# A mixer and cross-attention kernel whose opening gets four extra products and a first weight tile split in quarters

### What is the reference?

```python
def rms_norm(x, g):
    x32 = x.astype(jnp.float32)
    y = x32 * lax.rsqrt(jnp.mean(x32 * x32, axis=-1, keepdims=True) + RMS_EPS)
    return (y * g.astype(jnp.float32)).astype(x.dtype)
...
h = rms_norm(x, norm_mix[l])          # x: 1024 x 1024
p = h @ w_in[l]
p_a, p_b, p_c, p_d = jnp.split(p, splits, axis=-1)
...                                   # rwkv7, conformer, hgrn2, stick-breaking
y = jnp.concatenate([y_a, y_b, y_c, y_d], axis=-1).astype(x.dtype)
x = x + y @ w_out[l]
hx = rms_norm(x, norm_xattn[l])
mn = rms_norm(mem, norm_mem[l])
x = x + memory_cross_attention(hx, mn, xattn_wq[l], xattn_wk[l], xattn_wv[l], xattn_wo[l])
return rms_norm(x, norm_final)
```

### What does the change do?

Four things change. TensorE starts with four products of the block of ones with itself (128 by 128 by 512, plain float32) into a bank that is first used later; the block is now set first by VectorE. The load of the first half weight tile goes out ahead of that of `w_xw`. The two halves of the first weight tile are split by GpSimd in two pieces each (two channel tiles per piece), and TensorE and the load queue wait for them by a new count. In `OPENING`, step a0 moves ahead of step x1.

```diff
--- before.py
+++ after.py
@@ -36,6 +36,7 @@
 KK_SCALE = 2.0 ** 16
 LOOSE_SLOTS = 3
 SPLIT_SLOTS = 3
+WARM = 4
 
 
 C_R, C_K, C_V, C_XW, C_RG = 0, 256, 512, 768, 832
@@ -60,7 +61,7 @@
 FIRST_TILES = (("rw", 0, "k"), ("rw", 1, "k"), ("s", 0, "k"))
 XW = ("xw",)
 
-OPENING = "x0 x1 a0 a1 x2 a2 b0 x3 b1 b2 x4 b3 a3 c0 a4 x5 x6 a5 c1 c2 c3 x7 b4 b5 S c4 b6 a6 c5 c6 c7 b7 a7"
+OPENING = "x0 a0 x1 a1 x2 a2 b0 x3 b1 b2 x4 b3 a3 c0 a4 x5 x6 a5 c1 c2 c3 x7 b4 b5 S c4 b6 a6 c5 c6 c7 b7 a7"
 EXP_SET = "natural_log_exp_and_others"
 SIG_SET = "sigmoid_and_others"
 TILE_ORDER = (
@@ -506,6 +507,10 @@
                 return (len(split_kinds) + mem_parts.index((kind, part))) % SPLIT_SLOTS
             return split_kinds.index(kind) % SPLIT_SLOTS
 
+        def splits_of(half):
+
+            return half + 1 + min(half + 1, 2)
+
         def raw_slot(kind, part=0):
             return loose_kinds.index((kind, part)) % LOOSE_SLOTS
 
@@ -757,15 +762,16 @@
                 src = source(kind)
                 j = 2 * split_kinds.index(kind) + q
                 if j >= 2:
-                    sp.wait_ge(sem("w_split"), j - 1)
+                    sp.wait_ge(sem("w_split"), splits_of(j - 2))
                 sp.dma_start(wraw[:, q], src[:, 4 * q:4 * q + 4]).then_inc(sem(f"w_loaded{q}"), 16)
 
             sp.dma_start(chn[:], chan).then_inc(sem("chan_loaded"), 16)
             load_x(0)
-            sp.dma_start(B[:, X_WXW, 0:HALF], w_xw).then_inc(sem("xw_loaded"), 16)
             for n, kind in enumerate(FIRST_TILES):
                 for q in range(2):
                     load_raw(kind, q)
+                    if n == q == 0:
+                        sp.dma_start(B[:, X_WXW, 0:HALF], w_xw).then_inc(sem("xw_loaded"), 16)
                     load_x(2 * n + q + 1)
             load_x(KT - 1)
             sp.dma_start(fcst[:], fconst).then_inc(sem("consts_loaded"), 16)
@@ -828,14 +834,21 @@
                     pool.wait_ge(sem(f"w_loaded{q}"), 16 * (b + 1))
                     if b >= SPLIT_SLOTS:
                         tile_done(pool, split_kinds[b - SPLIT_SLOTS])
-                    hi, lo = (w[:, b % SPLIT_SLOTS, 4 * q:4 * q + 4, :] for w in (whi, wlo))
-                    done(pool, nc.gpsimd.tensor_scalar(hi, wraw[:, q], 1.0, 1.0, ALU.mult, ALU.mult), "w_hi")
-                    done(pool, nc.gpsimd.tensor_tensor(lo, wraw[:, q], hi.bitcast(F32), ALU.subtract), "w_split")
+                    parts = 1 if b else 2
+                    for part in range(parts):
+                        of = slice(part * 4 // parts, (part + 1) * 4 // parts)
+                        hi, lo = (w[:, b % SPLIT_SLOTS, 4 * q + of.start:4 * q + of.stop, :] for w in (whi, wlo))
+                        done(pool, nc.gpsimd.tensor_scalar(hi, wraw[:, q, of], 1.0, 1.0, ALU.mult, ALU.mult), "w_hi")
+                        done(pool, nc.gpsimd.tensor_tensor(lo, wraw[:, q, of], hi.bitcast(F32), ALU.subtract), "w_split")
 
         @block.tensor
         def _(pe):
             mm, tr = nc.tensor.matmul, nc.tensor.transpose
             heads = [slice(0, HD), slice(HD, P)]
+
+            pe.wait_ge(sem("ones_set"), 1)
+            for _ in range(WARM):
+                mm(last[:, :], B[:, X_ONES, 0:P], B[:, X_ONES, 0:P].unsqueeze(1).broadcast_to([P, 4, P]), start=True, stop=True)
 
             def xwp(k):
 
@@ -898,7 +911,9 @@
                     ring.pe_open(pe, key)
                 bank = ring.bank(key)
                 if h == 0 and k % 4 == 0:
-                    pe.wait_ge(sem("w_split"), 2 * n + k // 4 + 1)
+                    pe.wait_ge(sem("w_split"), splits_of(2 * n + k // 4) - (n == 0))
+                elif h == n == 0 and k % 2 == 0:
+                    pe.wait_ge(sem("w_split"), splits_of(k // 4))
                 wh, wl = whi[:, n % SPLIT_SLOTS, k, :], wlo[:, n % SPLIT_SLOTS, k, :]
                 mm(bank, wh, act_hi[:, k, cols], start=k == 0, stop=False)
                 mm(bank, wh, act_lo[:, k, cols], start=False, stop=False)
@@ -1675,11 +1690,11 @@
 
             ADD, SUB, MUL, MAX, MIN = ALU.add, ALU.subtract, ALU.mult, ALU.max, ALU.min
 
+            ok(V.memset(B[:, X_ONES, 0:P], 1.0 / D), "ones_set")
             for n_, e_ in enumerate(EPS):
                 ok(V.memset(der[:, DER["eps"] + n_:DER["eps"] + n_ + 1], e_),
                    "eps_set" if n_ == len(EPS) - 1 else "dve_step")
 
-            ok(V.memset(B[:, X_ONES, 0:P], 1.0 / D))
             ok(V.memset(raw[0:HD, HALF:HALF + 1], 0.0))
             dve.wait_ge(sem("chan_loaded"), 16)
             dve.wait_ge(sem("xw_loaded"), 16)
```

### What does the profiler show before the change?

One profiled execution on the slowest core, in us unless ns is written; L12 is line 12 of the kernel. 1 busy time (PEld: TensorE's weight loads), 2 busy tenths in 40 slices (PEclk: granted clock), 3 DMA queues, 4 the chain that ended last, 5 costly groups with the idle time before them and its releaser, 6 DMA issues.

```text
span 452.7 us, 11137 instructions; the slowest of 8 cores (448.6 to 452.7 us)
## 1 busy us (share of the span) xinstructions
PE 410.6 (91%) x4666; PEld 320.5 (71%) x4666; DVE 273.1 (60%) x509; ACT 198.7 (44%) x351; POOL 57.0 (13%) x55
## 2 busy tenths in 40 slices
PE   1999999998989899899999999798559999999994
PEld 0566776867778777668987878665349988489951
DVE  2894588988983435333886767756597876311202
ACT  3750415558584223005854426313588565231312
POOL 2940042030003600211004000000000000000000
PEclk9999998999999999999999999989669999999999
DMA  7694040400043600304600001001943585991001
GB/s 196 185 249 172 1 122 19 140 1 0 1 141 122 186 26 3 96 1 132 195 2 3 3 4 50 3 1 18 321 173 96 189 277 162 293 352 77 1 0 46
DMA packets 13009, 45.95 MB, mean 102 GB/s; under 512 B 1568, under 2 KB 1696, under 8 KB 11424
## 3 DMA queue, kind: packets, MB, share of 16 engines
q1 hardware_dynamic: 12960, 45.25, 31.9%
HBM read 44.72 MB, written 0.52 MB: 100 GB/s over the span
## 4 chain that ended last, share of the span: by engine, by line
PE 73%; DVE 12%; ACT 9%; issue 3%; DMA 2%; SPq 0%; DVEq 0%; ACTq 0%
PE bank L903 9%; PE bank L905 7%; PE bank L904 7%; PE units L931 6%; PE bank L919 6%; ACT A L1363 5%; PE units L1329 3%; PE units L1247 3%; PE bank L879 3%; PE bank L931 2%; DVE A L1667 2%; PE bank L880 2%; PE bank L881 2%; DMA A<-in_x 2%; PE units L848 2%
## 5 line engine op out<-in xcount | busy, mean ns | idle before, releaser
L903 PE MATMUL bank<-act_hi,whi 128*128 128x512 f32 x168 | 75.7, 451 | 0.3 <-DVE yT L1794 0.3
L905 PE MATMUL bank<-act_hi,wlo 128*128 128x512 f32 x168 | 67.8, 404 | 0.0
L904 PE MATMUL bank<-act_lo,whi 128*128 128x512 f32 x168 | 67.6, 402 | 0.0
L1363 ACT ACTIVATE A<-A 128x64 f32<-128x64 f32 (+4 forms) x78 | 46.6, 598 | 36.1 <-DVE A L1667 22.4
L931 PE MATMUL units<-A 64*64 64x64 f32 x1536 | 42.6, 221 | 5.9 <-issue 3.1
L931 PEld LDWEIGHTS units<-A 64*64 64x64 f32 x1536 | 37.6, 134 | 13.5 <-issue 12.4
L919 PE MATMUL bank<-h_own,loose 128*128 128x128 f32 (+1 forms) x288 | 41.2, 288 | 2.3 <-issue 2.3
L903 PEld LDWEIGHTS bank<-act_hi,whi 128*128 128x128 f32 x168 | 32.7, 194 | 14.2 <-issue 5.3
L832 POOL TENSOR_SCALAR whi<-wraw 128x512 fp32r<-128x512 f32 x24 | 18.8, 782 | 188.5 <-PE bank L905 105.3
L919 PEld LDWEIGHTS bank<-h_own,loose 128*128 128x128 f32 x288 | 36.7, 191 | 4.1 <-issue 3.0
L905 PEld LDWEIGHTS bank<-act_hi,wlo 128*128 128x128 f32 x168 | 32.5, 194 | 7.6
(11 more groups left out here) (291 smaller groups left out, 779.6 us busy)
## 6 DMA issues: line engine op xcount, KB each, us to landing
loose<-in_w_tiles SPq DMA_DIRECT2D x34, 512.0 KB, 4.6
wraw<-in_w_tiles SPq DMA_DIRECT2D x24, 256.0 KB, 4.7
A<-in_x SPq DMA_DIRECT2D x8, 512.0 KB, 6.2
w_out_sb<-in_w_out SPq DMA_DIRECT2D x4, 1024.0 KB, 13.7
wq_sb<-in_wq SPq DMA_DIRECT2D x4, 1024.0 KB, 13.1
wo_sb<-in_wo SPq DMA_DIRECT2D x4, 1024.0 KB, 21.7
vals<-in_mem SPq DMA_DIRECT2D x2, 512.0 KB, 6.4
x<-in_own SPq DMA_DIRECT2D x1, 512.0 KB, 7.1
```

What stands on the lines that cost most here:

```text
L903: mm(bank, wh, act_hi[:, k, cols], start=k == 0, stop=False)
L904: mm(bank, wh, act_lo[:, k, cols], start=False, stop=False)
L905: ins = mm(bank, wl, act_hi[:, k, cols], start=False, stop=k == KT - 1)
L1363: return nc.scalar.activation(out, in_, func, **kw)
```

### How fast was the old version?

| what | value |
|---|---|
| median of three runs | 456.22 us |
| the profiled execution's own time | 454.49 us |
| its span on the slowest core (core 1) | 452.7 us |
| spans of the eight cores | 448.6 to 452.7 us |
| TensorE matmul busy | 410.6 us, 91% of the span |
| VectorE / ScalarE / GpSimd busy | 60% / 44% / 13% |
| TensorE in the chain that ended last | 73% |
| first TensorE product starts at | 8.67 us |
| TensorE idle before the second x step | 0.66 us |

### Faster or slower?

The edit cost 0.51% of the run time.

The changed kernel is slower. Over 15 runs of each, its median is 458.37 us against 454.91 us. The ratio to the kernel before is 1.0051, with a 95% interval of 1.003 to 1.0072: about 2.3 us of 455.

What follows compares the result with a forecast made beforehand. TensorE was taken as the limit, full from 25 us, with VectorE's chain nearly as full. A 1.6 us earlier fourth x step, counted as about 1.5 us on average with small changes behind, gave 454.7 us, range 452.5 to 457.0.

Steps and rivals of the forecast that it cites:

- TensorE is full from 25 us on: Opening: TensorE is busy 5.00 of 5.00 us from 25 us, so earlier gains should reach the end unless VectorE interferes.
- The added products: Opening, before real work: four products taking 4.3 to 8.6 us from near 1.1 us cost nothing, perhaps raise the clock.
- a falling clock: Idle stretch before 10.0 us: if TensorE's clock falls again there, little of the raised clock is left.
- The later small weights: Opening loads: `w_xw` lands near 9.3 us instead of 7.93, its scaling done at 10.0, first `act_lo` at 11.3.
- The first products with the second weight tile (b0): Opening: third a step waits for `act_lo` until 17.66 us; fourth x step then starts near 20.4 instead of 22.07.
- The size of the gain, 1.6 us: Opening: fourth x step starts 1.6 us earlier, all that VectorE's chain permits; about 1.5 us counted on average.
- The way in which it could end slower: Opening: clock falls, later `w_xw` pushes the first two x and a steps to 19.2 us instead of 18.1, giving 457.3.

### Why was the prediction wrong?

The forecast was 454.7 us, at most 457.0, a gain of about 1.5 us; the changed kernel took 458.37 us and became slower. The main cause of the 2.3 us (ratio 1.0051, 1.003 to 1.0072) is the split of the first weight tile in four pieces on GpSimd. It delayed the split of the second tile, and TensorE waited for that: 2.01 us on average over the cores, where before the wait was 0.14. With the pieces alone put into the kernel before, the ratio was 1.0086 (1.0057 to 1.0114). With the pieces alone taken out of the changed kernel it was 1.0016 (0.9993 to 1.0039), and with the four added products taken out too it was 0.9994 (0.9971 to 1.0017).

- TensorE is full from 25 us on, so what it gains before that should reach the end: right, but it works for a loss as well. The changed kernel starts x3, TensorE's fourth step on the input tiles, 2.1 us later than before (22.93 against 20.83, means of the eight cores), the first product with the core's own rows 2.1 us later (59.39 against 57.27), and ends 2.3 us later.
- The added products end before real work is there, and may leave the clock raised: right, but it hardly lasted. They ran from 1.05 to 6.97 us on the slowest core, mostly at the lower level (their weight loads are 0.85 us apart up to 5.48 us), so together they took 5.92 us, inside the 4.3 to 8.6 forecast. The x step after them took 1.08 us instead of 1.97 on seven of eight cores. But from 10 to 15 us the mean granted clock was only 0.66 to 0.74 on five cores, and the slowest core ran all six products of a0, the first channel tile with the first weight tile, 0.43 us apart, as before the change. The forecast had them at the upper level, 1.3 us for the six; it named a falling clock as a risk only for the idle stretch before the first x step. No gain could be seen: with the products and without pieces the ratio to the kernel before was 1.0016, without either 0.9994. A clock that stays raised was not tested.
- The later small weights: their direction was right. On the mean of the cores VectorE's scaling of them starts at 8.90 us instead of 7.67 (on the slowest core at 9.78, where 9.3 had been forecast as their landing), the first `act_lo` ends at 11.16 instead of 9.79. With load order and step order alone changed the time was the same, ratio 0.9994.
- The first products with the second weight tile (b0) follow right behind a2, the third channel tile with the first weight tile, so that x3 starts near 20.4 us instead of 22.07: this is the step that failed. The sum followed the loads, VectorE and TensorE, but took it that the second tile's weights would be ready, as they had been at 18.80 us on the core read; with b0 forecast for about 19.0 that left 0.2 us to spare. It had no term for GpSimd at all, although the diff gives this engine eight operations for the first tile where it had four. On the slowest core the first tile's split now runs from 9.07 to 18.24 us, before from 9.30 to 15.03, and the second tile's first half is ready at 22.00; x3 started at 23.71.
- The size of the gain, 1.6 us, was also read too high. It came from the core that was slowest in the profile before, where the third `act_lo` ends at 17.66 us and six products of 0.23 us behind it would start the second tile at 19.0 instead of 20.60. The same sum from the means of the eight cores gives 17.28 plus 1.38, so 18.7 instead of 19.34, a gain of 0.7 us. So more than half of the gain was that core's own. With the pieces out, the second tile started at 19.81: the third `act_lo` was ready only at 17.99, and on four cores TensorE was late by itself after a first x step of 1.72 to 1.98 us.
- The way in which it could end slower was put down to a clock that falls and small weights that come late, at 457.3 us. The outcome was slower, but not by this way. The clock did fall, behind the first x step, on five cores. But without the products and with the late small weights that step ran at the lower pace on all eight cores (1.97 or 1.98 us), followed by two to six products of a0 at 0.43 us, and yet the ratio was 0.9994.

Why four pieces cost 3.3 us of GpSimd (from start to end 6.05 us before, 9.35 now, means of the cores) is seen where its rows stand against VectorE's. On the slowest core of the changed kernel `act_lo` ran on VectorE from 10.87, 13.34 and 16.35 us, each time for 1.30 us; the low part that GpSimd had begun 0.31 us later ended 0.59 us after VectorE did, each time (12.76, 15.23, 18.24). It took 1.58 us where it takes 0.72 alone. Before the change a low part of 512 columns, beside `act_lo` and then the sum of squares, took 2.13 us on core 1 (from 16.67 to 18.80) where it takes 1.29 alone. So half the columns cost three quarters of the time: the halved operation met VectorE as often as the whole one did, and four pieces met it about twice as often. An estimate from the durations that the operations have where VectorE does not hold them up puts the operations themselves at 4 x (0.41 + 0.72) = 4.5 us in pieces against 2 x (0.62 + 1.29) = 3.8 in halves, and four more pauses of 0.09 us between them; that is some 1.0 of the 3.3 us, and the rest is waiting. When VectorE's sums of squares were cut to 32 columns for three x tiles, with the pieces kept, GpSimd was done with the second tile's first half at 18.36 us instead of 21.07, of which 0.5 us came from weights that landed earlier.

The page "SBUF — State Buffer" of the Trainium skill, in its section "Who interferes with whom", states that a VectorE instruction with two SBUF inputs contends with a GpSimd instruction that reads SBUF, and that the second to issue is blocked until the first finishes. The trace agrees but for a small part: `act_lo` and the sum of squares both read two tensors from SBUF, and GpSimd's 0.72 us became 1.58, ending 0.59 us after VectorE, so some 0.13 us of the operation seems to have passed beside VectorE.

### What carries over to other kernels?

When a diff cuts an operation in pieces so that a first consumer starts sooner, add up the whole queue of the engine that does it, up to the next thing that another engine needs from it: here the first products came early, and the second tile 2.5 us late (21.07 against 18.62). Where that engine waits on a busy neighbour in each operation, halves don't cost half (1.58 us against 2.13 here), so count operations as well as columns. And read the size of a gain from all cores, as the slowest in a profile may be the one with the most to gain.

### What was not expected of the hardware?

- A raised clock of TensorE was soon lost again, and the length of the idle stretch alone does not tell when. In the changed kernel on core 3 the four products ended at 6.97 us, TensorE idled for 3.91 us, and the next x step still took 1.08 us; then the granted clock was 0.69 from 12 to 13 us, 0.50 (the lower level, 1.2 GHz) from 13 to 15 and 1.00 again from 16. On core 4 it idled for 2.15 us and the next x step took 1.75 us.
- A wait in mid stream did the same. With the pieces alone on the kernel before, it idled for 4.11 us on core 7 and the products after it took 0.63 us instead of 0.39; cores 0, 2, 3 and 6 had an x step of 1.98 us, 1.6 to 2.8 us behind the end of waits of 2.36, 2.96, 3.35 and 2.01 us. On core 3 the granted clock was 0.57 from 20 to 25 us.
- The granted clock missed the first slow stretch. Before the change it is shown as 1.00 from 10 to 15 us on core 1 while products follow each other by 0.43 us, so there the level is read from the durations.
- VectorE pays too. The full sum of squares took 1.64 us at 14.67 us on core 3 of the changed kernel, next to GpSimd, and 1.23 us before the change at 32.77 us on core 1, when GpSimd had nothing to do.
